# Loading the down stage of an expert layer in half buffers, on one Trainium2 core

## The chip, the core and the metric

The kernel runs on one core of a Trainium2 chip. A core has a matrix engine (TensorE, PE in the profile), a vector engine (VectorE, DVE), an activation engine (ScalarE, ACT), a general engine (GpSimd, POOL) and a queue engine (SyncE, SP) that issues transfers. Engines run their own instruction streams and meet at semaphores. Sixteen DMA engines move data for all of them. The metric is the device time in microseconds (us) of one execution, less is better.

## What is computed

One layer of a bidirectional encoder is applied to two sequences, A with 512 tokens and B with 256, of width 1024, with shared weights: a mixer (differential attention and an mLSTM, both projected from one input product), then an expert layer (PEER), then a gated projection of a side input, then a final norm. The change is in the expert layer and touches nothing that it computes:

```python
xf = rms_norm(x)                       # tokens x 1024
q = xf @ wq                            # 8 heads, two halves of 128
s1, s2 = q_half1 @ keys1, q_half2 @ keys2
v1, i1 = top_k(s1, 16);  v2, i2 = top_k(s2, 16)
sc, ci = top_k(v1[:, :, None] + v2[:, None, :], 16)      # 16 of 256 pairs
idx = i1[ci // 16] * 128 + i2[ci % 16]                   # one of 16384 experts
g = softmax(sc)
a = einsum('td,tkd->tk', xf, u[idx])                     # 128 experts a token
out = einsum('tk,tkd->td', gelu(a) * g, v[idx])
```

`u` and `v` have 16384 rows of 1024 float32 numbers, 64 MB each.

## The kernel before

**Two ways to the same sum.** For the two tiles of 128 tokens of sequence B the kernel follows the reference: POOL gathers row k of each token's experts from `u` (one *row* of this text is 128 gathered rows of 4 KB, one for each partition), DVE forms the dot product with the token (step "dot", L1632), and after gelu and gate (step "coef") POOL gathers from `v` and DVE adds the weighted row (step "row", L1647). That is 256 dots and 256 rows. The gathers (L646) go in that order into a ring of `u_rows` buffers, of which four are used from the up stage on, so a gather waits for the use of the one four before it.

For the four tiles of sequence A (512 tokens, `DTOK`) it is cheaper to compute all 16384 experts. They are taken in 128 blocks (`NK`) of 128 experts.

**The up stage** (128 blocks). SP loads block n of `u` transposed (L550, 512 KB, four buffers), ACT casts it to bf16 (L1208), DVE makes the rest that the cast dropped (`split_u`, L1542, two blocks ahead of PE), PE multiplies in 24 matmuls (L950), ACT takes the gelu (L1275) and stores it in the scratch `scr_gelu` (L1277). Beside it the gates are made dense. For each of the four tiles, the search (top 16 of the keys and pairs) runs on DVE; at the tile's first block PE turns its tables (L970), and in 16 units of 8 tokens DVE builds one-hot matrices (L1706 to L1710), PE multiplies them (L962) and ACT evacuates (L1286). After four units ACT stores the gates in the scratch `scr_g` (L1291, 2 MB).

A plan in plain Python says which steps DVE does at which block n (`plan_up`). Tile t has its units spread over `TILE_SLOTS` blocks from block 14 on, the search for tile t+1 runs beside tile t, and dots (the list `sparse`) fill in: about one a block, two a block in the last tile, which has no search beside it. At block n DVE does `split_u(n + 2)` first, then tables, builds, and then the listed steps in order. What is left of the list goes over to the down stage, two steps a block.

**The down stage** (128 blocks in 32 groups of `GRP` = 4). SP loads for a group 16 KB of each partition of `v` (`load_v`, 2 MB), the stored gelu values and the gates (`load_weights`, 1 MB each). Each of the three has two buffers of a group. For block n: ACT casts `v` (L1313, four blocks ahead) and DVE makes its rest (L1739, three ahead); DVE multiplies gelu and gates (`weigh`, L1729, two ahead, in place in `af`), ACT casts the product (L1318), DVE makes its rest (`split_product`, L1734), PE does 24 matmuls into all eight banks (L995), and DVE does its two rows.

SP's instructions stand in one queue: a wait holds all behind it. The queue behind the last block of `u` is: v of group 0, (all of `u` split) v of group 1, (all gates and gelus of the first groups stored) weights of groups 0 and 1, two blocks of a later stage's weights, and then for each group g from 2: v after split 4g-4 of v, and the weights after split 4g-4 of the product.

Of the kernel before, what the change touches and what calls it, by code (L numbers as in the profile page):

```python
# [31 lines left out]
NT = 6  # L32
TOK = NT * P
H = 4
# [8 lines left out]
NK = 128  # L43
# [26 lines left out]
ONCE = {"gates_done": 2, "gates_copied": 2, "gate_abs": 1, "gate_exp": 1, "gate_ln": 1, "rows_done": 1,  # L70
# [82 lines left out]
TILE_SLOTS = 28  # L153
# [7 lines left out]
def plan_up(dots):  # L161
# [10 lines left out]
    for t in range(ND):  # L172
# [10 lines left out]
        if t + 1 < ND:  # L183
            at[n0 + TILE_SLOTS - 1] += [("scale", 3 + t, 0)]
    return at, sparse
# [11 lines left out]
def hymba_layer(nc, x_a, x_b, pT_a, pT_b, norm_mix, w_in, gate_w, gate_b, conv_w, lambda_qk, attn_gain,  # L197
# [3 lines left out]
    with ctx:  # L201
# [245 lines left out]
        v_ready = [sem("v_ready0"), sem("v_ready1")]  # L447
        ga_ready = [sem("ga_ready0"), sem("ga_ready1")]
# [54 lines left out]
        def _(sp):  # L503
# [64 lines left out]
            sp.wait_ge(u_split, NK)  # L568
            load_v(1)
            for i in range(2):  # L570
                sp.wait_ge(g_out[i], 16 * PARTS // 2)
                sp.wait_ge(ga_out[i], 16 * GRP)
            load_weights(0)
            load_weights(1)
            for n in (2 * PER_SEQ, 2 * PER_SEQ + 1):
                load_block(n)
            for g in range(2, NGRP):
                load_v(g)
                if g == 2:
                    for i in range(2):  # L580
                        sp.wait_ge(ga_out[i], 16 * NK // 2)
                load_weights(g)
# [110 lines left out]
        def _(pe):  # L693
# [63 lines left out]
            def mixing_slots(s):  # L757
# [32 lines left out]
                def qk_transposes(u):  # L790
                    pe.wait_ge(q["rope_done"], u + 1)
# [98 lines left out]
            def queries(s):  # L890
# [6 lines left out]
                def score(h):  # L897
                    pe.wait_ge(q["pq_copied"], h + 1)
# [7 lines left out]
                for h in range(2 * PH):  # L906
# [3 lines left out]
                    if h >= 2:  # L910
                        pe.wait_ge(q["pq_copied"], h - 1)
# [106 lines left out]
        def _(act):  # L1018
# [50 lines left out]
            def columns(s):  # L1069
                q, t0, nt = Q[s], FIRST_TILE[s], TILES[s]  # L1070
                for c in range(2 * H):
                    act.wait_ge(q["conv_done"], c + 1)
# [745 lines left out]
```

## Time and profile before

| | us |
|---|---|
| median of 3 runs | 2637.7 (2620.75 to 2647.01) |
| profiled execution, its own time | 2638.31 |
| span of that execution | 2636.6 |
| PE busy | 2319.6 |
| DVE busy | 1853.5 |
| ACT busy | 786.5 |
| POOL busy | 773.7 |

The span is the time from the first to the last instruction, and the execution's own time adds what lies around it. Busy time is time in which an engine works at something; matmuls are pipelined and their ends are modelled. DMA has no line of busy time; its share is the mean over the 16 DMA engines. The granted clock of TensorE is given as a fraction of full speed. "Idle before" is the time that an engine stood still just before an instruction, and the arrow names what it waited for last.

### The profile page before, as it was taken

The numbers are of one execution on the slowest core, as the hardware profiler recorded it, in microseconds if no ns is written. First come the engines' busy times: TensorE is split into PE (matmuls) and PEld (weight loads), VectorE is DVE, ScalarE is ACT, GpSimd is POOL, SyncE is SP. The second block draws the span as 40 slices with busy tenths as digits, with TensorE's granted clock in tenths as the row PEclk, the third lists the DMA queues.
The fourth block names the chain that finished last, engine by engine and source line by source line (L and its number), as shares of the span: only waits on it lengthen the run. The fifth ranks groups of instructions, "written<-read, shape, count | busy, mean of one in ns | idle before, by whom it ended". The sixth has DMA issues, their size and how long they took to land.

```text
span 2636.6 us, 27146 instructions
## 1 busy us (share of the span) xinstructions
PE 2319.6 (88%) x9992; PEld 1138.0 (43%) x9992; DVE 1853.5 (70%) x3509; ACT 786.5 (30%) x1218; POOL 773.7 (29%) x616
## 2 busy tenths in 40 slices
PE   6989998887899889999998999688888889798796
PEld 4446643445355335454454454233333333333342
DVE  2350197778646789999999987677677777777512
ACT  3241112117022234444444544222222222222211
POOL 0000101211656013223232444344344444444100
PEclk9989998988999989999999999899989999999898
DMA  4323313223879548687777999998989999899401
GB/s 159 128 77 119 132 65 111 74 83 122 292 248 365 185 145 309 235 316 279 279 275 266 333 365 369 360 349 305 339 298 349 319 331 325 323 332 326 147 8 48
DMA packets 238932, 625.40 MB, mean 237 GB/s; under 512 B 17616, under 2 KB 83536, under 8 KB 231632
## 3 DMA queue, kind: packets, MB, share of 16 engines
q1 hardware_dynamic: 141424, 275.49, 29.9%
q0 software_dynamic: 75776, 274.76, 29.2%
q10 hardware_dynamic: 21600, 73.41, 7.1%
q8 instruction: 80, 1.31, 0.2%
q14 instruction: 52, 0.43, 0.0%
HBM read 547.05 MB, written 76.55 MB: 237 GB/s over the span
## 4 chain that ended last, share of the span: by engine, by line
DVE 34%; PE 32%; DMA 26%; issue 3%; ACT 2%; POOL 2%; SPq 1%; DVEq 0%; ACTq 0%
PE ps L709 20%; DMA arena<-scr_gates 16%; DVE arena L1632 5%; DVE arena L1542 4%; DMA arena<-peer_v,pk 4%; DMA arena<-peer_u,pk 4%; DVE arena L1647 3%; PE ps L810 3%; DVE arena L1739 3%; DVE arena L1710 2%; PE ps L995 2%; PE ps L950 2%; DVE pk L1568 2%; DVE pk L1565 2%; POOL arena L646 2%
## 5 line engine op out<-in xcount | busy, mean ns | idle before, releaser
L995 PE MATMUL ps<-arena 128*128 128x512 bf16 x3072 | 709.7, 395 | 134.9 <-DVE arena L1734 134.9
L950 PE MATMUL ps<-arena 128*128 128x512 bf16 x3072 | 688.9, 384 | 24.0 <-DVE arena L1542 17.6
L646 POOL DMA_INDIRECT arena<-peer_u,pk x256 | 361.3, 1411 | 692.0 <-DVE pk L1632 627.2
L709 PE MATMUL ps<-arena 128*128 128x512 f32 (+2 forms) x1552 | 551.3, 513 | 6.2 <-ACT arena L1168 2.5
L995 PEld LDWEIGHTS ps<-arena 128*128 128x128 bf16 x3072 | 308.0, 101 | 536.6 <-DVE arena L1739 121.8
L646 POOL DMA_INDIRECT arena<-peer_v,pk x256 | 362.2, 1415 | 478.2 <-DVE arena L1647 446.1
L950 PEld LDWEIGHTS ps<-arena 128*128 128x128 bf16 x3072 | 300.2, 99 | 384.2 <-DVE arena L1542 23.8
L709 PEld LDWEIGHTS ps<-arena 128*128 128x128 f32 x1552 | 285.7, 193 | 253.2 <-issue 237.0
L1647 DVE SCALAR_TENSOR_TENSOR arena<-arena,pk 128x1024 f32<-128x1024 f32 x256 | 328.2, 1282 | 77.3 <-DMA arena<-peer_v,pk 67.9
L1632 DVE CUSTOM_DVE_ANT_0 arena<-arena 128x1024 f32<-128x1024 f32 x256 | 308.1, 1219 | 90.6 <-DMA arena<-peer_u,pk 89.4
L1313 ACT ACTIVATE arena<-arena 128x1024 bf16<-128x1024 f32 x128 | 134.3, 1051 | 544.5 <-DMA arena<-peer_v 441.5
L1729 DVE TENSOR_TENSOR arena<-arena 128x512 f32<-128x512 f32 x128 | 87.7, 686 | 119.5 <-DMA arena<-scr_gates 119.5
L1275 ACT ACTIVATE arena<-ps 128x512 f32<-128x512 f32 x128 | 76.4, 597 | 315.8 <-PE ps L950 296.7
L1542 DVE TENSOR_TENSOR arena<-arena 128x1024 bf16<-128x1024 f32 x128 | 156.0, 1220 | 18.3 <-ACT arena L1208 18.1
L1739 DVE TENSOR_TENSOR arena<-arena 128x1024 bf16<-128x1024 f32 x128 | 155.8, 1218 | 8.4 <-ACT arena L1313 8.4
L1208 ACT ACTIVATE arena<-arena 128x1024 bf16<-128x1024 f32 x128 | 135.5, 1060 | 55.3 <-ACT arena L1275 25.9
L1286 ACT ACTIVATE arena<-ps 128x512 f32<-128x512 f32 x128 | 126.0, 1089 | 50.2 <-PE ps L962 48.1
L629 POOL TENSOR_SCALAR_AFFINE_SELECT arena<-arena 128x128 f32<-128x128 f32 x48 | 20.8, 453 | 353.3 <-ACT arena L1090 352.9
L810 PE MATMUL ps<-arena 128*128 128x512 f32 x216 | 109.9, 632 | 14.9 <-ACT small L1076 14.9
L1318 ACT ACTIVATE arena<-arena 128x512 bf16<-128x512 f32 x128 | 79.3, 620 | 77.9 <-DVE arena L1729 77.5
L1734 DVE TENSOR_TENSOR arena<-arena 128x512 bf16<-128x512 f32 x128 | 87.5, 684 | 10.3 <-ACT arena L1318 10.3
L962 PE MATMUL ps<-arena 128*128 128x128 bf16 x1024 | 71.7, 222 | 20.7 <-DVE arena L1710 20.7
(170 smaller groups left out, 1675.4 us busy)
## 6 DMA issues: line engine op xcount, KB each, us to landing
arena<-uT SPq DMA_DIRECT2D x128, 512.0 KB, 5.5
arena<-peer_v SPq DMA_DIRECT2D x32, 2048.0 KB, 19.4
scr_gelu<-arena ACTq DMA_DIRECT2D x128, 256.0 KB, 5.0
scr_gates<-arena ACTq DMA_DIRECT2D x16, 2048.0 KB, 11.5
arena<-scr_gelu SPq DMA_DIRECT2D x32, 1024.0 KB, 9.7
arena<-scr_gates SPq DMA_DIRECT2D x32, 1024.0 KB, 17.2
arena<-w_in SPq DMA_DIRECT2D x14, 2048.0 KB, 8.1
arena<-peer_wq SPq DMA_DIRECT2D x8, 2048.0 KB, 10.9
```

The lines of the kernel that those rows point to most:

```text
L646: g.indirect_dma_start(out=u_rows[place], out_offset=None, in_=peer_u if r < NS * NSLOT else peer_v, in_offset=bass.IndirectOffsetOnAxis(a ...
L709: mm = nc.tensor.matmul(out, lhs(c), rhs(c), start=(c == 0), stop=(c == n - 1))
L810: nc.tensor.matmul(ps[:, 6 + grp % 2, :], hT[s][:, c, t * P:(t + 1) * P], W[:, n % 2, c, :], start=(c == 0), stop=False)
L950: mm = nc.tensor.matmul(ps[:, n % 2, :], w[n % 4][:, c, :], x[:, c, :], start=(c == 0 and w is uh and x is xh), stop=(c == DC - 1 and w is ...
L995: mm = nc.tensor.matmul(ps[:, 2 * t + half, :], abf[b][:, pa, k, t * P:(t + 1) * P], vbf[b][:, pv, k, half * 512:half * 512 + 512], start= ...
L1208: a.activation(uh[n % 4], uf[:, n % 4].rearrange("p (c n) -> p c n", c=DC), ACT.Copy).then_inc(uh_done, 1)
L1286: ins = a.activation(gst[p % 2][:, :, at:at + 4].rearrange("p k t -> p t k"), ps[:, 2 + 2 * (u % 2) + b, :].rearrange("p (t k) -> p t k", ...
L1313: a.activation(vbf[b][:, 0, k], vf[b][:, k], ACT.Copy).then_inc(vh_done, 1)
L1542: v.tensor_tensor(ul[n % 4], x, uh[n % 4], ALU.subtract).then_inc(u_split, 1)
L1632: v.tensor_tensor_reduce(x, x, xn[:, i], 1.0, 0.0, ALU.mult, ALU.add, dots[:, i, k:k + 1]).then_inc(row_used, 1)
L1647: v.scalar_tensor_tensor(x, u_rows[place], coef[:, i, k:k + 1], x, ALU.mult, ALU.add).then_inc(row_used, 1)
L1739: v.tensor_tensor(vbf[b][:, 1, k], vf[b][:, k], vbf[b][:, 0, k], ALU.subtract).then_inc(vl_done, 1)
```

## The change

`TILE_SLOTS` goes from 28 to 27. The last unit of gates falls at block 120 instead of 124, and the blocks 122 to 126 lie behind the last tile; the plan puts three steps of the list at each.

The loads of `v` and of the gelu values are cut in two blocks each, every half with its own semaphore (`v_ready[h % 4]`, `a_ready[h % 4]`), so there are four half buffers of each in the same space. The gates are still loaded by the group, and wait for the products of the group before (`weighed`) and not for their split. The queue of SP is written in a new order, at the start and for each group.

Ten semaphores of the mixer, which each sequence had for itself, are used by both, and the waits of A count from what B has left. That is the same edit at all ten places; one stands here.

```diff
-TILE_SLOTS = 28
+TILE_SLOTS = 27
...
+    for n in range(FIRST + ND * TILE_SLOTS, NK - 1):
+        at[n] += take(sparse, 3)
     return at, sparse
...
-            def load_v(g):
+            def load_v(h):
+                if h >= 4:
+                    sp.wait_ge(vl_done, 2 * (h - 3))
+                k = 2 * (h % 2)
+                sp.dma_start(vf[h // 2 % 2][:, k:k + 2], v_blocks[:, 2 * h:2 * h + 2, :]).then_inc(v_ready[h % 4], 16)
+
+            def load_a(h):
+                if h >= 4:
+                    sp.wait_ge(act_done, 2 * (h - 3))
+                k = 2 * (h % 2)
+                sp.dma_start(af[h // 2 % 2][:, k:k + 2], scr_a[2 * h:2 * h + 2].rearrange("k p n -> p k n")).then_inc(a_ready[h % 4], 16)
+
+            def load_gates(g):
                 if g >= 2:
-                    sp.wait_ge(vl_done, GRP * (g - 1))
-                sp.dma_start(vf[g % 2], v_blocks[:, g * GRP:(g + 1) * GRP, :]).then_inc(v_ready[g % 2], 16)
-
-            def load_weights(g):
-                if g >= 2:
-                    sp.wait_ge(act_done, GRP * (g - 1))
-                b = g % 2
-                sp.dma_start(af[b], scr_a[g * GRP:(g + 1) * GRP].rearrange("k p n -> p k n")).then_inc(ga_ready[b], 16)
-                sp.dma_start(gf[b], scr_g[:, :, g * GRP:(g + 1) * GRP].rearrange("s p k n -> p s (k n)")).then_inc(ga_ready[b], 16)
+                    sp.wait_ge(weighed, GRP * (g - 1))
+                sp.dma_start(gf[g % 2], scr_g[:, :, g * GRP:(g + 1) * GRP].rearrange("s p k n -> p s (k n)")).then_inc(gates_in[g % 2], 16)
...
             load_v(0)
-            sp.wait_ge(u_split, NK)
             load_v(1)
+            sp.wait_ge(best_ready, NT)
+            for i in range(2):
+                sp.wait_ge(ga_out[i], 16 * GRP)
+            for h in range(4):
+                load_a(h)
             for i in range(2):
                 sp.wait_ge(g_out[i], 16 * PARTS // 2)
-                sp.wait_ge(ga_out[i], 16 * GRP)
-            load_weights(0)
-            load_weights(1)
+            sp.wait_ge(g_mm, UNITS)
+            load_gates(0)
+            load_gates(1)
+            sp.wait_ge(u_split, NK)
+            load_v(2)
+            load_v(3)
...
             for g in range(2, NGRP):
-                load_v(g)
...
-                load_weights(g)
+                load_v(2 * g)
+                load_a(2 * g)
+                load_gates(g)
+                load_v(2 * g + 1)
+                load_a(2 * g + 1)
...
-                if k == 0:
-                    act.wait_ge(v_ready[b], 16 * (n // GRP // 2 + 1))
+                if n % 2 == 0:
+                    act.wait_ge(v_ready[n // 2 % 4], 16 * (n // 8 + 1))
...
-                        pe.wait_ge(q["silu_done"], 2 * H)
+                        pe.wait_ge(q["silu_done"], ONCE["silu_done"] * (s == "A") + 2 * H)
```

**SP, behind the last load of `u`** (L550 before, L554 now). `peer_v` is the load of v, `scr_gelu` that of the gelu values, `scr_gates` that of the gates, `ple_w_gate` a later stage's weights; the names in brackets are the semaphores waited for. Before:

```order
L550 DMA arena<-uT 128x1024 [waits u_split] x124
L555 DMA arena<-peer_v 128x4096 [waits score_out1_A,score_out0_A,ps_copied_A]
L555 DMA arena<-peer_v 128x4096 [waits u_split]
L561 DMA arena<-scr_gelu 128x4x512 [waits g_out1,ga_out1,ga_out0,g_out0]
L562 DMA arena<-scr_gates 128x16x128
L561 DMA arena<-scr_gelu 128x4x512
L562 DMA arena<-scr_gates 128x16x128
L507 DMA arena<-ple_w_gate 128x8x512 [waits pq_done_A] x2
L555 DMA arena<-peer_v 128x4096 [waits vl_done]
L561 DMA arena<-scr_gelu 128x4x512 [waits act_done,ga_out1,ga_out0]
L562 DMA arena<-scr_gates 128x16x128
```

Now:

```order
L560 DMA arena<-peer_v 128x2048 [waits score_out1_A,score_out0_A,ps_copied_A]
L560 DMA arena<-peer_v 128x2048
L566 DMA arena<-scr_gelu 128x2x512 [waits ga_out1,ga_out0,best_ready]
L566 DMA arena<-scr_gelu 128x2x512 x3
L571 DMA arena<-scr_gates 128x16x128 [waits g_mm,g_out1,g_out0]
L571 DMA arena<-scr_gates 128x16x128
L560 DMA arena<-peer_v 128x2048 [waits u_split]
L560 DMA arena<-peer_v 128x2048
L511 DMA arena<-ple_w_gate 128x8x512 [waits pq_done_A] x2
L560 DMA arena<-peer_v 128x2048 [waits vl_done,ga_out1,ga_out0]
L566 DMA arena<-scr_gelu 128x2x512 [waits act_done]
L571 DMA arena<-scr_gates 128x16x128 [waits weighed]
```

The gelu values and gates of the first two groups now stand ahead of the wait for all of `u`; from group 2 on the gates are behind the first half of the gelu values.

**DVE, from the split of block 126 or 127 of `u` into the down stage** (L1542 before, L1560 now, is the split; L1647 and L1665 are rows, L1739 and L1759 splits of v, L1729 and L1749 products, L1734 and L1754 splits of products). Before:

```order
L1542 TENSOR_TENSOR arena<-arena 128x1024
L1632 ISA arena,pk<-arena 128x1024
L1632 ISA pk 128x1
L1635 MEMSET small 128x2
L1638 TENSOR_TENSOR pk<-pk 128x128
L1739 TENSOR_TENSOR arena<-arena 128x1024 x3
L1729 TENSOR_TENSOR arena<-arena 128x512 x3
L1739 TENSOR_TENSOR arena<-arena 128x1024
L1734 TENSOR_TENSOR arena<-arena 128x512
```

Now:

```order
L1560 TENSOR_TENSOR arena<-arena 128x1024
L1665 SCALAR_TENSOR_TENSOR arena<-arena,pk 128x1024 x3
L1560 TENSOR_TENSOR arena<-arena 128x1024
L1665 SCALAR_TENSOR_TENSOR arena<-arena,pk 128x1024 x6
L1759 TENSOR_TENSOR arena<-arena 128x1024 x3
L1749 TENSOR_TENSOR arena<-arena 128x512 x3
L1759 TENSOR_TENSOR arena<-arena 128x1024
L1754 TENSOR_TENSOR arena<-arena 128x512
```

Behind the last split of `u` stood one dot and the end of the dots; now six rows stand there, and three more ahead of that split.

## Rows read from the trace of the kernel before

**Rows 1.** Page, busy us of each engine (share of the span) and instructions.

```profile
PE 2319.6 (88%) x9992; PEld 1138.0 (43%) x9992; DVE 1853.5 (70%) x3509; ACT 786.5 (30%) x1218; POOL 773.7 (29%) x616
```

**Rows 2.** Page, the chain that ended last, share of the span by line.

```profile
PE ps L709 20%; DMA arena<-scr_gates 16%; DVE arena L1632 5%; DVE arena L1542 4%; DMA arena<-peer_v,pk 4%; DMA arena<-peer_u,pk 4%; DVE arena L1647 3%; PE ps L810 3%; DVE arena L1739 3%; DVE arena L1710 2%; PE ps L995 2%; PE ps L950 2%; DVE pk L1568 2%; DVE pk L1565 2%; POOL arena L646 2%
```

**Rows 3.** Busy time by stretch: length, busy (count), clock, DMA share, GB/s.

```profile
1301.00:1471.60 170.60, 163.55 (x935) 81.58 (x933) 167.05 (x369) 78.34 (x91) 50.65 (x32) 0.98 0.77 278
1471.60:1642.60 171.00, 170.71 (x982) 85.15 (x979) 135.64 (x207) 77.19 (x91) 81.16 (x55) 1.00 0.97 364
...
1662.00:1709.40 47.40, 39.81 (x164) 17.01 (x165) 34.30 (x36) 11.54 (x16) 22.25 (x14) 0.88 1.00 369
1709.40:2433.80 724.40, 621.32 (x2695) 269.76 (x2693) 547.40 (x564) 175.57 (x223) 317.74 (x227) 0.94 0.91 327
2433.80:2487.20 53.40, 48.60 (x217) 21.24 (x215) 32.41 (x34) 7.14 (x10) 15.97 (x11) 0.97 0.62 207
```

**Rows 4.** Groups of 1709.4 to 2433.8: busy, mean ns | idle before, releasers.

```profile
L995 PE MATMUL ps<-arena 128*128 128x512 bf16 x2695 | 622.0, 395 | 103.1 <-DVE arena L1734 103.1
...
L1647 DVE SCALAR_TENSOR_TENSOR arena<-arena,pk 128x1024 f32<-128x1024 f32 x228 | 292.3, 1282 | 72.2 <-DMA arena<-peer_v,pk 63.9 <-DVE arena L1647 0.5
...
L1729 DVE TENSOR_TENSOR arena<-arena 128x512 f32<-128x512 f32 x112 | 76.9, 686 | 104.8 <-DMA arena<-scr_gates 104.8
```

**Rows 5.** Timeline of SP's queue: start, us, line (gate loads of groups 3, 4, 31).

```profile
1709.41 0.51 SPq L562 DMA_DIRECT2D arena<-scr_gates  x1
...
1734.12 0.51 SPq L562 DMA_DIRECT2D arena<-scr_gates  x1
...
2433.80 0.51 SPq L562 DMA_DIRECT2D arena<-scr_gates  x1
```

**Rows 6.** Timeline of DVE, products of three blocks of one group.

```profile
1731.27 0.68 DVE L1729 TENSOR_TENSOR arena<-arena 128x512 f32<-128x512 f32 x1
...
1736.20 0.68 DVE L1729 TENSOR_TENSOR arena<-arena 128x512 f32<-128x512 f32 x1
...
1751.28 0.69 DVE L1729 TENSOR_TENSOR arena<-arena 128x512 f32<-128x512 f32 x1 [4.13 <-DMA arena<-scr_gates]
```

**Rows 7.** Page, DMA issues: engine, count, KB each, median us to landing.

```profile
arena<-peer_v SPq DMA_DIRECT2D x32, 2048.0 KB, 19.4
...
arena<-scr_gates SPq DMA_DIRECT2D x32, 1024.0 KB, 17.2
...
arena<-peer_v,pk POOLq DMA_INDIRECT x256, 8.7
```

**Rows 8.** Timeline of PE: table turn, last up blocks, first and later groups.

```profile
1471.57 0.49 PE L970 MATMUL ps<-ident,pk 128*128 128x128 f32 x3
...
1632.05 10.52 PE L950 MATMUL ps<-arena 128*128 128x512 bf16 x48
1662.12 22.97 PE L995 MATMUL ps<-arena 128*128 128x512 bf16 x96 [19.54 <-DVE arena L1734]
...
1728.92 20.88 PE L995 MATMUL ps<-arena 128*128 128x512 bf16 x96 [2.90 <-DVE arena L1734]
```

**Rows 9.** Timeline of DVE, end of the up stage, start of the down stage.

```profile
1633.27 1.22 DVE L1542 TENSOR_TENSOR arena<-arena 128x1024 bf16<-128x1024 f32 x1
...
1644.83 3.49 DVE L1739 TENSOR_TENSOR arena<-arena 128x1024 bf16<-128x1024 f32 x3 [8.41 <-ACT arena L1313]
1658.33 1.90 DVE L1729 TENSOR_TENSOR arena<-arena 128x512 f32<-128x512 f32 x3 [10.01 <-DMA arena<-scr_gates]
...
1661.28 0.69 DVE L1734 TENSOR_TENSOR arena<-arena 128x512 bf16<-128x512 f32 x1
```

**Rows 10.** Timeline of POOL: two gathers that nothing holds.

```profile
1498.23 1.98 POOL L646 DMA_INDIRECT arena<-peer_u,pk  x1 [0.30 <-issue]
1500.51 1.99 POOL L646 DMA_INDIRECT arena<-peer_u,pk  x1 [0.31 <-issue]
```

**Rows 11.** Busy time of one group, columns as in rows 3.

```profile
1734.10:1759.10 25.00, 20.94 (x90) 9.05 (x89) 19.42 (x21) 6.23 (x9) 10.66 (x8) 0.93 0.94 337
```

More of the change, by code:

```diff
@@ L69 @@
 NORM_TILES = {"mixB": 2, "mixA": 4, "ffnB": 2, "ffnA": 4, "ple": 6, "fin": 6}
-ONCE = {"gates_done": 2, "gates_copied": 2, "gate_abs": 1, "gate_exp": 1, "gate_ln": 1, "rows_done": 1,
+ONCE = {"conv_done": 8, "silu_done": 8, "ps_done": 16, "pq_copied": 16, "nm_done": 8, "mem_squared": 8, "rope_done": 4,
+        "gates_done": 2, "gates_copied": 2, "gate_abs": 1, "gate_exp": 1, "gate_ln": 1, "rows_done": 1,
         "cols_trans": 1, "cols_done": 2, "cvar": 2, "crstd": 2, "pads_made": 3}
@@ L446, in hymba_layer @@
         g_out = [sem("g_out0"), sem("g_out1")]
-        v_ready = [sem("v_ready0"), sem("v_ready1")]
-        ga_ready = [sem("ga_ready0"), sem("ga_ready1")]
+        v_ready = [sem(f"v_ready{i}") for i in range(4)]
+        a_ready = [sem(f"a_ready{i}") for i in range(4)]
+        gates_in = [sem("gates_in0"), sem("gates_in1")]
         vh_done, vl_done = sem("vh_done"), sem("vl_done")
@@ L567, in _ @@
             load_v(0)
-            sp.wait_ge(u_split, NK)
             load_v(1)
+            sp.wait_ge(best_ready, NT)
[3 more added lines that the diff above has]
+                load_a(h)
             for i in range(2):
                 sp.wait_ge(g_out[i], 16 * PARTS // 2)
-                sp.wait_ge(ga_out[i], 16 * GRP)
-            load_weights(0)
-            load_weights(1)
+            sp.wait_ge(g_mm, UNITS)
[4 more added lines that the diff above has]
+            load_v(3)
             for n in (2 * PER_SEQ, 2 * PER_SEQ + 1):
                 load_block(n)
+            for i in range(2):
+                sp.wait_ge(ga_out[i], 16 * NK // 2)
             for g in range(2, NGRP):
-                load_v(g)
-                if g == 2:
-                    for i in range(2):
-                        sp.wait_ge(ga_out[i], 16 * NK // 2)
-                load_weights(g)
+                load_v(2 * g)
[3 more added lines that the diff above has]
+                load_a(2 * g + 1)
             sp.wait_ge(act_done, NK)
@@ L790, in qk_transposes @@
                 def qk_transposes(u):
-                    pe.wait_ge(q["rope_done"], u + 1)
+                    pe.wait_ge(q["rope_done"], ONCE["rope_done"] * (s == "A") + u + 1)
                     if u >= 1:
@@ L897, in score @@
                 def score(h):
-                    pe.wait_ge(q["pq_copied"], h + 1)
+                    pe.wait_ge(q["pq_copied"], ONCE["pq_copied"] * (s == "A") + h + 1)
                     if h >= 2:
@@ L1122, in exps @@
                 def exps(m):
-                    act.wait_ge(q["nm_done"], m + 1)
+                    act.wait_ge(q["nm_done"], ONCE["nm_done"] * (s == "A") + m + 1)
                     if m >= 2:
@@ L1176, in take_scores @@
                 def take_scores(h):
-                    act.wait_ge(q["ps_done"], h + 1)
+                    act.wait_ge(q["ps_done"], ONCE["ps_done"] * (s == "A") + h + 1)
                     if h >= 2:
@@ L1187, in queries @@
                     if h >= 2:
-                        act.wait_ge(q["ps_done"], h - 1)
+                        act.wait_ge(q["ps_done"], ONCE["ps_done"] * (s == "A") + h - 1)
                     elif h == 0:
@@ L1431, in rotate @@
                     if u:
-                        dve.wait_ge(q["rope_done"], u)
+                        dve.wait_ge(q["rope_done"], ONCE["rope_done"] * (s == "A") + u)
                     v.tensor_tensor(rot[:, 0], x1, cos, ALU.mult)
@@ L1459, in mlstm_out @@
                     if m >= 2:
-                        dve.wait_ge(q["mem_squared"], m - 1)
+                        dve.wait_ge(q["mem_squared"], ONCE["mem_squared"] * (s == "A") + m - 1)
                     link(v.tensor_scalar(hs, num[:, 0, 0:P], rden[:, 0:1], None, ALU.mult))
@@ L1726, in weigh @@
                 if k == 0:
-                    dve.wait_ge(ga_ready[b], 32 * (n // GRP // 2 + 1))
+                    dve.wait_ge(gates_in[b], 16 * (n // GRP // 2 + 1))
+                if n % 2 == 0:
+                    dve.wait_ge(a_ready[n // 2 % 4], 16 * (n // 8 + 1))
                 x3 = af[b][:, k].rearrange("p (s n) -> p s n", s=PARTS)
```

8 lines of the change are left out of this document (4 added, 4 removed).

## Prediction

> **What bounds the kernel now.** The first view is the page's line of busy times, which says only that PE and DVE lead [rows 1]. The second is the chain of waits that ended last, summed by line: the largest DMA entry is the load of the gates, 16% of the span [rows 2]. These loads exist only in the down stage, so the third view is the busy time by stretch [rows 3]. The reader is to see four stretches there. A search tile of the up stage (28 blocks, three such tiles) takes 170.6 us with DVE busy 167.05 and PE 163.55: DVE leads, with little slack on PE. The last tile and what follows it (30 blocks, no search) takes 171.0 us with PE always busy and the DMA engines at a share of 0.97 and 364 GB/s. Then PE is idle for 19.5 us [rows 8]. The steady down stage, 724.4 us, has PE at 86%, DVE at 76%, and DMA at 0.91 and 327 GB/s.
>
> The fourth view is the queue of SP: from the gate load of group 3 to that of group 31 [rows 5] are 28 groups, so one group of four blocks takes 724.4/28 = **25.87 us**. What sets that? The DVE timeline of one group [rows 6] has its products 4.93 us apart as long as nothing is missing (1731.27 to 1736.20), so DVE alone would take 19.7 us for four; PE needs 20.9 for 96 matmuls [rows 8]. But the third product after the load waits: gates issued at 1734.12 [rows 5] are there at 1751.28, 17.2 us later, which is the median landing time [rows 7]. DVE is ready for that product after two blocks, about 10 us, and such a wait is 4.13 us even after its rows have come late. The wait sums to 104.8 us, and PE's own idle time in the stretch, 103.1, comes from it [rows 4]. So the down stage is bound by a load asked for too late, with the DMA engines close behind.
>
> **The order of loads (steady stage).** Before, the gates of group g were issued when block 4g-5 was split, and the product of block 4g runs two blocks ahead. Now SP issues the first half of the activations and then the gates once block 4g-7 is split. The semaphore named for the gates comes earlier still, but they stand in SP's queue behind the activations, whose wait decides. That is two blocks more: 20 us or more of DVE work against a landing time of 17.2. The second halves are needed four blocks after their issue as well, and so are both halves of the v rows. The copies on ACT, which run four blocks ahead and stand in front of the cast of the product, keep their distance. The gate wait should go. I count the extra issues of SP at nothing: a gate issue takes 0.51 us [rows 5] in a queue that mostly waits; if that were not so, five issues would still be under a tenth of a group.
>
> What is late next is the DMA system. A group moves 0.327 x 724.4 / 28 = 8.46 MB. One gathered row for each partition is 128 x 4 KB = 0.524 MB; ten rows move to the up stage (below), so 246 of 256 remain, 7.8 for a group where there were 8.14: 8.29 MB. At 327/0.91 = 359 GB/s for a full share and a share of 0.97, as in the last tile, that is 23.8 us. The gathers give the same from the other side: their ring of four buffers ran the 56 rows planned there in 171.0 us, 3.05 us a row, in a DMA system as full as this [rows 3], and 7.8 x 3.05 = 23.8. The bounds are 23.1 (a share of 1.00) and 25.87 (nothing gained). I take **24.3**, close to the row that resembles it most, a little above it because SP's loads now come in bursts of 2.5 and 1.5 MB where the last tile had 0.5 MB at a time: 28 x (25.87 - 24.3) = **-44 us**.
>
> The Trainium skill ("DMA: Bandwidth & Descriptors", Specifications) gives a limit of about 358 GB/s for HBM per core, by which a group could not go below 23.2 us. The rows went over it, 364 and 369 GB/s in [rows 3], so the measurement decides, and the sum does not use the limit.
>
> The first eight blocks took 47.4 us (group 3's load less the first matmul), with 4.2 MB of late weights beside them. I leave them at that. The last eight, after group 31's load, took 53.4; at the new pace they take 48.6: **-4.8**.
>
> **27 blocks a tile.** Each search tile now has one block less: PE loses 5.2 us of work (half of 10.52 in [rows 8]), DVE one split and one dot, about 2.3. DVE leads there, so a tile falls from 170.6 to between 164.8 (DVE's work alone) and 168.3 (its idle time kept). I take 167.3, and the last tile starts 10 us earlier, at 1461.6. It gives this back: 33 blocks remain instead of 30, 171.0 + 15.6 = 186.6 us for PE, so the nominal end of the up stage is 1648.2 against 1642.6.
>
> But in the five slots behind the last tile three rows are planned a slot, fifteen where two slots had carried three steps before. Between the split of block 124 and that of block 127 stand eight rows, and behind the latter six more, ahead of the first DVE work of the down stage. Before, the split of block 127 began 161.7 us after the tile began (1633.27 less 1471.57), 27 slots. So now DVE starts slot 122 at 1461.6 + 161.7 = 1623.3, and eight rows at 3.05 bring it to 1647.7, the split to 1648.9. PE wants it at 1643.0, so PE waits 5.9 us and the up stage ends at 1654.1. Six more rows and that split hold DVE until 1667.2. Then come three splits of v, three products, a fourth split and the first split product, without waits 3.49 + (1661.28 + 0.69 - 1658.33) = 7.1 us [rows 9]: first matmul at 1674.3 where it was 1662.1 [rows 8]. That is **+12.2 us**. Bounds: at 2.28 us a row, the spacing of POOL's gathers when nothing holds them [rows 10], PE isn't late and DVE is done at 1656.4: +1.4. At 3.39 (47.4 us for 14 gathers, the stretch with the fullest DMA system in [rows 3]): +16.9.
>
> The gates no longer count here. The landing of their last store, and the loads behind it, held DVE for 10.0 us [rows 9]; that store goes out four blocks earlier, and the loads have landed before DVE comes. That gain is real but the rows cover it: where DVE waited for gates it now works off rows. The ten rows come back in the lower row count of the down stage, already in the 8.29 MB.
>
> The semaphores shared by both sequences change a compared number, not a wait; the split waits add an instruction to DVE and ACT each two blocks, nothing beside 25 us. No compute is added.
>
> **Sum.** +12.2 - 44 - 4.8 = -36.6. The profiled execution took 2638.3, so 2602; the median of the runs is 2637.7, 0.6 lower, so the same sum holds for it. One per cent, 26 us, is about what can be told from no change.
>
> **Rivals.**
> *Everything overlaps.* Rows at POOL's pace at the boundary (+1.4), groups at 23.4 us (-69), -4.8: 2566. For it: eight blocks ran in 47.4 us even with the 4.2 MB of weights beside them, 23.7 for four. Against it: four buffers hold the gathers to their landing time.
>
> *The DMA system is the bound already.* A share of 0.91 may be all that this mix gives in long stretches; the groups stay at 25.9 and the boundary costs its 12: 2650. Groups at 25 give about 2624. For it: a good group, 25.0 us with little waiting, has a share of 0.94 [rows 11], and the wait for gates would only turn into waits for rows. Against it: the last tile has the same 50:50 mix of gathers and plain loads and reaches 0.97. In the same class is the case that the earlier issue does nothing because each load lands later in a fuller queue.
>
> *Slower: the rows are starved.* SP now keeps up to 4 MB asked for, beside a ring of four rows. Each row's landing grows with that backlog, DVE works the rows in order, and its products queue behind them. The place is the row step in each block; the price is 3.39 us a row, as while SP's queue was full at the start of the down stage. 7.8 x 3.39 = 26.4 us a group, +16, and +17 at the boundary: 2671. It decides from about 3.3 us a row, where the rows cost more than the gate wait did. Against it: as soon as DVE slows, SP's waits hold its loads back, so the backlog limits itself. The Trainium skill ("DMA: Bandwidth & Descriptors", Queues, rings and completion order) has a rule behind this rival: each DMA engine goes round the queues that have work, a packet at a time, whoever issued it, so a fuller SP queue takes turns from the gathers. The 3.39 us row agrees with it.
>
> **Chances.** Forecast 0.52 (0.06 of it, groups above 24.7 us, within 1%), everything overlaps 0.14, bound already 0.22, starved 0.12. So faster 0.60, same 0.28, slower 0.12. The range goes from 2558 (groups at 23.1, boundary +2) to 2652, which takes in the third case and leaves out the starved one and a little below.
>
> **What would show it.** In the changed profile: the wait of the product for the gates near nothing, in place of 104.8; groups of 24.3 us and a DMA share of 0.95 or more in the steady stretch; idle time of DVE before the row step up from 72.2 to more than 100. The fourth table turn near 1461.6; PE idle some 6 us ahead of the last up blocks for the split of u; first down matmul near 1674, with DVE busy or waiting for rows, not for gates, ahead of it. Wrong if: the groups stay at 25 us with the gates' wait gone (bound already), gathers land in over 10.5 us where the median was 8.7 [rows 7] (starved), or PE starts the down stage before 1665.

## The result: 0.965 of the time before

The changed kernel takes 2539.0 us (median of 4 runs) against 2635.3 in the same sessions, a ratio of 0.965 (95% interval 0.962 to 0.968). The profiled execution took 2543.6 us, its span 2541.8. The forecast was 2602, range 2558 to 2652: the sign was right, the size was not; the gain is 96 us where 37 were forecast.

Busy time by stretch in the changed kernel, columns as in [rows 3]. The stretches are the last search tile, the last tile, the idle time of PE, the start, the steady stage and the end:

```profile
1295.10:1463.10 168.00, 158.52 (x907) 79.29 (x907) 164.75 (x365) 76.60 (x90) 49.84 (x32) 0.98 0.76 274
1463.10:1663.70 200.60, 188.82 (x1051) 92.59 (x1051) 152.35 (x223) 81.84 (x97) 91.42 (x66) 0.98 0.98 362
1663.70:1682.70 19.00, 0.04 (x2) 0.06 (x2) 11.13 (x12) 6.97 (x9) 3.76 (x4) 0.58 1.05 395
1682.70:1708.40 25.70, 25.70 (x110) 11.12 (x110) 23.21 (x25) 6.54 (x10) 13.29 (x9) 0.91 1.05 388
1708.40:2334.60 626.20, 594.21 (x2697) 262.00 (x2696) 536.27 (x556) 182.42 (x228) 291.13 (x219) 0.99 1.02 376
2334.60:2392.70 58.10, 58.02 (x269) 25.98 (x266) 40.75 (x44) 9.04 (x12) 19.68 (x14) 1.00 0.68 232
```

The steady stage is the whole story: 626.2 us where it was 724.4, at 376 GB/s and a DMA share of 1.02. (The share adds up the times of all packets, so over 1 it means that packets of one engine overlap in time.) Of the 98 us, 71 are idle time of PE (103.1 to 32.0) and 27 its busy time (622.0 to 594.7). The busy time fell with the clock: in the steady stage before, the granted clock fell to the lower of its two levels, 1.2 GHz, 19 times, 89 us in all, and now 3 times, 14 us in all. It can be seen at the start too: PE stands for 19.0 us, and in the 25.7 us behind that it is always busy, at a mean clock of 0.91. The groups of that stretch, columns as in [rows 4]:

```profile
L1013 PE MATMUL ps<-arena 128*128 128x512 bf16 x2697 | 594.7, 381 | 32.0 <-DVE arena L1754 31.2
...
L1665 DVE SCALAR_TENSOR_TENSOR arena<-arena,pk 128x1024 f32<-128x1024 f32 x220 | 282.1, 1282 | 86.9 <-DMA arena<-peer_v,pk 81.6
...
L1749 DVE TENSOR_TENSOR arena<-arena 128x512 f32<-128x512 f32 x112 | 76.7, 685 | 0.0
```

DVE no longer waits for the gates at all (104.8 us before), and is idle a little longer before the row step: 86.9 us where it was 72.2. The gate loads of groups 3 and 31 in SP's queue answer [rows 5]: 28 groups in 626.1 us, **22.36 us each**.

```profile
1708.44 0.47 SPq L571 DMA_DIRECT2D arena<-scr_gates  x1
...
2334.56 0.47 SPq L571 DMA_DIRECT2D arena<-scr_gates  x1
```

The landing times (columns as in [rows 7]) are shorter for the gates, and the same for a row:

```profile
arena<-peer_v SPq DMA_DIRECT2D x64, 1024.0 KB, 15.3
...
arena<-scr_gates SPq DMA_DIRECT2D x32, 1024.0 KB, 12.8
...
arena<-peer_v,pk POOLq DMA_INDIRECT x256, 8.9
```

At the boundary, timelines of PE (table turn of the last tile, last up blocks, first down block), of DVE (the last dots, the last split of `u`, the last row ahead of the down stage, the first split product) and of SP's queue:

```profile
1463.15 0.55 PE L988 MATMUL ps<-ident,pk 128*128 128x128 f32 x3 [0.35 <-DVE pk L1635]
...
1645.55 12.52 PE L968 MATMUL ps<-arena 128*128 128x512 bf16 x48 [7.11 <-DVE arena L1560]
...
1682.67 17.69 PE L1013 MATMUL ps<-arena 128*128 128x512 bf16 x71 [18.96 <-DVE arena L1754]
```

```profile
1638.94 1.22 DVE L1650 CUSTOM_DVE_ANT_0 arena<-arena 128x1024 f32<-128x1024 f32 x1 [8.02 <-DMA arena<-peer_u,pk]
...
1657.09 1.22 DVE L1560 TENSOR_TENSOR arena<-arena 128x1024 bf16<-128x1024 f32 x1
...
1669.01 1.28 DVE L1665 SCALAR_TENSOR_TENSOR arena<-arena,pk 128x1024 f32<-128x1024 f32 x1 [0.36 <-DMA arena<-peer_v,pk]
...
1681.84 0.69 DVE L1754 TENSOR_TENSOR arena<-arena 128x512 bf16<-128x512 f32 x1 [5.19 <-ACT arena L1336]
```

```profile
1624.01 1.21 SPq L560 DMA_DIRECT2D arena<-peer_v  x2
1625.33 2.91 SPq L566 DMA_DIRECT2D arena<-scr_gelu  x4
```

SP asks for v and gelu values of the first groups, 4.2 MB, at 1624 to 1628; from 1631 on a dot waits 8.02 us for its row. The four gathers issued from 1623.5 to 1631.2 landed after 15.4 to 17.9 us, the next one, of 1640.4, after 9.2. PE waits 7.11 us for the split of `u`, DVE works rows until 1670.3, and the first down matmul is at 1682.67 instead of 1662.12. The boundary lost what was forecast, and more.

SP's loads were not alone. ACT issues the last store of gates, 2 MB, at 1625.09, into the same stretch. What each queue moved from 1628 to 1636 (packets, MB, share of 16 engines; q10 has ACT's stores, q1 SP's loads, q0 POOL's gathers):

```profile
q10 hardware_dynamic: 100, 1.62, 47.3%
q1 hardware_dynamic: 164, 1.06, 37.7%
q0 software_dynamic: 115, 0.46, 15.7%
```

The gathers moved 15% of 3.15 MB, at 393 GB/s in all; from 1612 to 1622 they had moved 2.01 of 3.41 MB, at 341 GB/s.

### The profile page after: what moved, and what is told of

The parts are those of the page before. It is cut to its first block, busy times and chain, and to the rows that moved or that the text cites. A ratio compares the mean times of both kernels' runs of the same rounds, so it can differ in the third digit from the quotient of the medians.

```text
span 2541.8 us, 27272 instructions
## 1 busy us (share of the span) xinstructions
PE 2285.8 (90%) x9992; PEld 1128.1 (44%) x9992; DVE 1852.3 (73%) x3509; ACT 787.8 (31%) x1218; POOL 758.3 (30%) x616
## 4 chain that ended last, share of the span: by engine, by line
DVE 35%; PE 33%; DMA 21%; issue 4%; POOL 3%; ACT 3%; SPq 1%; DVEq 0%; ACTq 0%
PE ps L727 20%; DMA arena<-peer_v,pk 14%; DVE arena L1650 5%; DVE arena L1560 4%; PE ps L1013 4%; DVE arena L1665 4%; POOL arena L664 3%; DMA arena<-peer_u,pk 3%; PE ps L828 3%; DVE arena L1728 3%; DMA arena<-peer_v 2%; DVE pk L1586 2%; DVE pk L1583 2%; PE ps L968 2%; DVE arena L1759 2%
## 5 line engine op out<-in xcount | busy, mean ns | idle before, releaser
L1013 PE MATMUL ps<-arena 128*128 128x512 bf16 x3072 | 678.0, 382 | 51.0 <-DVE arena L1754 50.2
L968 PE MATMUL ps<-arena 128*128 128x512 bf16 x3072 | 687.4, 383 | 31.4 <-DVE arena L1560 24.7
L664 POOL DMA_INDIRECT arena<-peer_u,pk x256 | 368.0, 1437 | 686.6 <-DVE pk L1650 621.3
L1013 PEld LDWEIGHTS ps<-arena 128*128 128x128 bf16 x3072 | 299.2, 98 | 429.8 <-DVE arena L1759 45.4
L968 PEld LDWEIGHTS ps<-arena 128*128 128x128 bf16 x3072 | 299.6, 99 | 390.6 <-DVE arena L1560 31.9
L664 POOL DMA_INDIRECT arena<-peer_v,pk x256 | 340.2, 1329 | 401.4 <-DVE arena L1665 364.6
L1665 DVE SCALAR_TENSOR_TENSOR arena<-arena,pk 128x1024 f32<-128x1024 f32 x256 | 328.3, 1282 | 99.9 <-DMA arena<-peer_v,pk 93.7
L1560 DVE TENSOR_TENSOR arena<-arena 128x1024 bf16<-128x1024 f32 x128 | 156.1, 1220 | 17.4 <-ACT arena L1226 17.2
L1759 DVE TENSOR_TENSOR arena<-arena 128x1024 bf16<-128x1024 f32 x128 | 155.8, 1218 | 0.0
L1754 DVE TENSOR_TENSOR arena<-arena 128x512 bf16<-128x512 f32 x128 | 87.6, 685 | 8.5 <-ACT arena L1336 8.5
L980 PEld LDWEIGHTS ps<-arena 128*128 128x128 bf16 x1024 | 65.0, 99 | 51.3 <-DVE arena L1728 39.3
```

What stands on the lines that cost most here:

```text
L664: g.indirect_dma_start(out=u_rows[place], out_offset=None, in_=peer_u if r < NS * NSLOT else peer_v, in_offset=bass.IndirectOffsetOnAxis(a ...
L968: mm = nc.tensor.matmul(ps[:, n % 2, :], w[n % 4][:, c, :], x[:, c, :], start=(c == 0 and w is uh and x is xh), stop=(c == DC - 1 and w is ...
L980: mm = nc.tensor.matmul(ps[:, 2 + 2 * (u % 2) + i // 4, (i % 4) * P:(i % 4 + 1) * P], oh[:, u % 2, 0, i // 2, :, i % 2], oh[:, u % 2, 2 + ...
L1013: mm = nc.tensor.matmul(ps[:, 2 * t + half, :], abf[b][:, pa, k, t * P:(t + 1) * P], vbf[b][:, pv, k, half * 512:half * 512 + 512], start= ...
L1560: v.tensor_tensor(ul[n % 4], x, uh[n % 4], ALU.subtract).then_inc(u_split, 1)
L1665: v.scalar_tensor_tensor(x, u_rows[place], coef[:, i, k:k + 1], x, ALU.mult, ALU.add).then_inc(row_used, 1)
```

## Experiments

Each kernel is the changed one (or the one named) with the edit shown. "Blocks" is the count of products that DVE made from 1720 to 2300 us, a stretch that lies in the steady stage of every kernel: 580 x 4 / blocks is the time of a group. Idle times, in us, are those of that stretch too. Ratios are to the kernel before in the same sessions, with their 95% interval; it took 2629.5 us beside e1 to e4, 2632.1 beside e5 to e8 and 2630.0 beside e9 and e10. "Late" gates are asked for as before the change, "early" ones sooner; e7 and the changed kernel have 27 blocks a tile, the others 28.

| kernel | loads of v and gelu | gates | row buffers | blocks | idle for gates | idle for rows | median us, ratio |
|---|---|---|---|---|---|---|---|
| before | whole group | late | 4 | 89 | 88.1 | 51.9 | 2635 |
| e3 | whole group | early | 4 | 93 | 0 | 125.2 | 2604, 0.990 (0.988 to 0.993) |
| e4 | halves | late | 4 | 96 | 11.2 | 92.2 | 2576, 0.979 (0.977 to 0.982) |
| e1 | halves | early | 4 | 102 | 0 | 79.3 | 2536, 0.964 (0.961 to 0.966) |
| e9 | whole group | late | 6 | 91 | 130.1 | under 9.7 | 2624, 0.997 (0.995 to 1.000) |
| e8 | whole group | early | 6 | 107 | 0 | 1.6 | 2509, 0.954 (0.951 to 0.957) |
| changed | halves | early | 4 | 104 | 0 | 73.9 | 2539, 0.965 (0.962 to 0.968) |
| e7 | halves | early | 6 | 107 | 0.8 | under 11.5 | 2510, 0.954 (0.951 to 0.957) |

"Halves" stands for two things that no run took apart: each load is half as large, and the first half of a group is asked for two blocks sooner, for its buffer is free sooner. The places in SP's queue differ a little too: with early gates and halves (e1) the gates stand behind the first half of the gelu values, with early gates and whole groups (e3) ahead of the gelu values.

### The tiles and the boundary: e1, e2

e1 takes the tiles back:

```diff
-TILE_SLOTS = 27
+TILE_SLOTS = 28
...
-    for n in range(FIRST + ND * TILE_SLOTS, NK - 1):
-        at[n] += take(sparse, 3)
```

> The changed kernel with 28 blocks a tile and no steps planned behind the last tile, as before; only the loads of the down stage are changed. My theory (the steady gain is the gates asked for in time, the boundary a loss by the rows planned behind the last tile): groups of 22.4 us as in the changed kernel, first down matmul near 1655 to 1662 instead of 1682.7, so about 2520 us (0.957 of before). Rival (the 27 blocks a tile and the rows moved ahead carry part of the gain): groups near 23.0 and 2545 or more. Rival (my forecast's limit on the DMA system was right and the changed profile lucky): groups of 24, 2590.

Measured: 2535.5 us, 0.9636 (0.9609 to 0.9663), the same as the changed kernel's 0.965. First down matmul at 1662.05, groups of (2331.85 - 1690.78)/28 = 22.9 us. So the new loads carry the whole gain. The forecast of 2520 missed: the groups take 22.9 us, as the rival had it, and not 22.4. The rows moved ahead do shorten a group, and cost as much at the boundary.

The shared semaphores are in all of these kernels, and no run takes them out. The traces leave nothing to them: the last tile of e1 begins at 1470.96, before the change at 1471.57, and from the last down matmul to the end of the span it is 149 us both before the change and behind it.

e2 keeps 27 blocks a tile and leaves the rows to the down stage:

```diff
-        at[n] += take(sparse, 3)
+        at[n] += take(sparse, 1)
```

> The changed kernel with one step instead of three in each of the five slots behind the last tile: all dots are done there, no rows. My theory (eight rows ahead of the last split of u, and six behind it, hold DVE): the last up blocks do not wait for the split of u, the up stage ends near 1649, first down matmul near 1660, groups 22.5 with ten more rows in them: about 2522 us. Rival (the burst of 4.2 MB asked for at once holds the few dots too, however few they are): first matmul at 1672 or later, 2532.

Measured: 2543.9 us, 0.968 (0.966 to 0.971). The first matmul (timeline of PE) and the steady stage (columns as in [rows 3]) of e2:

```profile
1663.52 33.39 PE L1013 MATMUL ps<-arena 128*128 128x512 bf16 x144 [15.65 <-DVE arena L1754]
```

```profile
1690.80:2328.10 637.30, 590.66 (x2693) 259.80 (x2692) 546.02 (x564) 181.94 (x228) 303.79 (x227) 1.00 1.02 376
```

The start of the down stage is 19 us earlier than in the changed kernel, as my theory has it, and nothing is won: the groups take 22.76 us instead of 22.36. Per row it is nearly the same price, 22.36/7.8 = 2.87 and 22.76/8.14 = 2.80 us. What the ten rows cost at the boundary comes back in the steady stage, so what counts is how many rows are left to gather, hardly where they stand. The forecast of 2522 missed this.

### Gates or halves: e3, e4

e3 (on e1) loads v and the gelu values by the group again, with the gates still early (the loops alone are shown):

```diff
-                load_v(2 * g)
-                load_a(2 * g)
-                load_gates(g)
-                load_v(2 * g + 1)
-                load_a(2 * g + 1)
+                load_v(g)
+                load_gates(g)
+                load_a(g)
```

> 28 blocks a tile; v and gelu values loaded by the group of four blocks, as before, into two buffers; only the gates are asked for earlier (ahead of the gelu values in SP's queue, behind the products of the group before). My theory (the late gates are the cause): most of the gain is here already; the gelu values, still asked for ten us ahead with 9.7 us to land, become the next wait, groups of 23.0 to 24.0, 2550 to 2575 us. Rival (the half buffers are what counts, since they keep more loads in flight): groups stay at 25 or more, 2610 to 2640.

e4 (on e1) keeps the halves and asks for the gates as late as before:

```diff
-                    sp.wait_ge(weighed, GRP * (g - 1))
+                    sp.wait_ge(act_done, GRP * (g - 1))
...
                 load_v(2 * g)
                 load_a(2 * g)
-                load_gates(g)
                 load_v(2 * g + 1)
                 load_a(2 * g + 1)
+                load_gates(g)
```

> 28 blocks a tile; v and gelu values in half buffers as in the changed kernel, but the gates last in each group's loads and behind the split of the group before, as before. My theory: the gate wait is as long as before or longer, groups of 25.5 to 26.5, 2625 to 2650 us. Rival (the half buffers count): groups of 22.5 to 24, 2530 to 2580.

Measured: e3 2604.2 us, 0.990 (0.988 to 0.993); e4 2576.0 us, 0.979 (0.977 to 0.982). Both theories of mine fell. The rival, that the halves count, came near in e3 (groups of 24.98 us where it had 25 or more) and was met in e4. The steady stretches, columns as in [rows 3] and [rows 4], of e3:

```profile
1689.90:2389.20 699.30, 614.00 (x2681) 267.19 (x2680) 545.73 (x564) 183.75 (x224) 320.41 (x228) 0.95 0.95 339
```

```profile
L1657 DVE SCALAR_TENSOR_TENSOR arena<-arena,pk 128x1024 f32<-128x1024 f32 x227 | 290.9, 1282 | 153.6 <-DMA arena<-peer_v,pk 146.0 <-DVE arena L1657 0.5
```

and of e4:

```profile
1709.70:2381.90 672.20, 607.27 (x2700) 265.88 (x2698) 546.94 (x564) 180.09 (x224) 320.08 (x227) 0.97 0.97 352
```

```profile
L1663 DVE SCALAR_TENSOR_TENSOR arena<-arena,pk 128x1024 f32<-128x1024 f32 x228 | 292.1, 1281 | 113.4 <-DMA arena<-peer_v,pk 106.8
...
L1747 DVE TENSOR_TENSOR arena<-arena 128x512 f32<-128x512 f32 x112 | 76.7, 684 | 11.9 <-DMA arena<-scr_gates 11.8
```

In e3 the wait for the gates is gone altogether, and the groups still take 24.98 us: the wait stands at the row step now, 153.6 us where it was 72.2. In e4 the gates are released where they were before, yet their wait is 11.9 us in all: they land after 15.2 us instead of 17.2, and the rows hold DVE back somewhat longer, so it comes later to the product. Late gates cost 40 us even so (e4 against e1, 2576.0 and 2535.5), and part of that shows as a wait for rows: 106.8 us where the same stage of e1 has 87.6. Neither the gates nor the halves alone are the cause; a second limit stands behind the first. The waits put it at the gathers, and the next runs test that.

### The ring of gathers: e5 to e9

e5 and e7 (on e2) change the number of buffers that the gathers from v turn through, three and six for four:

```diff
-        b = min(range(3 if r < early else 6 if r < wide else 4), key=lambda n: last[n])
+        b = min(range(3 if r < early else 6 if r < wide else 4 if r < NS * NSLOT else 3), key=lambda n: last[n])
```

```diff
+        b = min(range(3 if r < early else 6 if r < wide else 4 if r < NS * NSLOT + 2 else 6), key=lambda n: last[n])
...
+        v_rows = u_rows[:4] + [view(W_AT + 4096, D), view(W_AT + 4096 + D, D)]
...
+            sp.wait_ge(row_used, 2 * NS * NSLOT)
+            load_block(2 * PER_SEQ + 1)
...
```

The two new buffers lie in the space of a later stage's second weight block, whose load (2 MB) moves behind the last row.

> The kernel of e2 (27 blocks a tile, no rows in the up stage, groups of 22.76 us) with three buffers in place of four for the gathers from v. Theory 1 (the steady stage is bound by the bytes that the DMA engines move, 376 GB/s at a share of 1.02): one gather less in flight shortens the landing of the others, groups of 22.8 to 23.8, 2545 to 2575 us. Theory 2 (it is bound by the landing time of a row times the depth of the ring): a row costs a third more, 3.73 us for 2.80, groups of 29 to 30, 2720 to 2760 us.

> The kernel of e2 with six buffers for the gathers from v (two in the space of a later stage's second weight block, whose load moves behind the last row). Theory 1 (bytes): the DMA engines are full already, each gather lands later, groups of 22.4 to 22.8, 2535 to 2545 us. Theory 2 (ring depth): rows no longer late, groups fall to PE's 20.9 to 21.3, 2490 to 2500.

Measured: e5 2707.1 us, 1.030 (1.026 to 1.033); e7 2509.8 us, 0.954 (0.951 to 0.957). The stretch from 1720 to 2300 of e5, its row step and its gathers (columns as in [rows 3], [rows 4], [rows 7]), then of e7:

```profile
1720.00:2300.00 580.00, 473.98 (x1950) 201.82 (x1988) 398.07 (x412) 138.61 (x165) 222.45 (x166) 0.91 0.87 300
```

```profile
L1665 DVE SCALAR_TENSOR_TENSOR arena<-arena,pk 128x1024 f32<-128x1024 f32 x166 | 212.6, 1281 | 178.2 <-DMA arena<-peer_v,pk 174.1
```

```profile
arena<-peer_v,pk POOLq DMA_INDIRECT x166, 7.6
```

```profile
1720.00:2300.00 580.00, 555.82 (x2528) 250.83 (x2577) 520.20 (x538) 161.30 (x212) 361.22 (x217) 1.00 1.05 390
```

```profile
L1671 DVE SCALAR_TENSOR_TENSOR arena<-arena,pk 128x1024 f32<-128x1024 f32 x217 | 277.8, 1280 | 11.5
```

```profile
arena<-peer_v,pk POOLq DMA_INDIRECT x217, 9.8
```

Three buffers: 580/166 = 3.49 us a row, a landing of 7.6 us, DVE waiting 174 us for rows. Four (e2): 580/207 = 2.80 us and 8.9 us. A buffer comes round in 3 x 3.49 = 10.5 us and in 4 x 2.80 = 11.2 us. The traces show what that round trip is made of: in e2, on the mean, 8.7 us to landing, 0.7 until the row step takes it, 1.3 for the row, 0.5 until the next gather into that buffer; in e5 it is 7.5, 1.2, 1.3 and 0.5. So the round trip of a gather divided by the buffers sets the pace, and with one less in flight the trip gets shorter by 0.7 us only.

Six: 2.67 us a row, and DVE waits no more for rows. Here the ring is not the limit: of a round trip of 16 us a landed row lies 4.5 in its buffer until DVE takes it. e5 came out between its two theories, near the one of the ring (2707 for 2720 to 2760): the trip does shorten, but far too little to make up for a buffer. e7 did too (2510 for 2490 to 2500, with groups of 580 x 4/107 = 21.7 us).

e6 (on e2) leaves out the gate loads from group 2 on, and the waits for them, so its products there use old gates:

```diff
                 load_a(2 * g)
-                load_gates(g)
                 load_v(2 * g + 1)
...
```

> The kernel of e2 without the loads of the gates from group 2 on (left out: the products there use stale gates); a group moves 1.05 MB of 8.5 less, and the rest is as it was. Theory 1 (bytes): groups fall from 22.76 to PE's own 20.9 to 21.3, about 2495 us. Theory 2 (ring depth): rows land somewhat sooner, groups of 22 to 22.8, 2520 to 2545.

Measured: 2502.5 us, 0.951 (0.948 to 0.954), with 109 blocks in the stretch. Its row step and gathers:

```profile
L1664 DVE SCALAR_TENSOR_TENSOR arena<-arena,pk 128x1024 f32<-128x1024 f32 x221 | 283.2, 1282 | 49.5 <-DMA arena<-peer_v,pk 39.1 <-DVE arena L1664 0.5
```

```profile
arena<-peer_v,pk POOLq DMA_INDIRECT x222, 7.4
```

With an eighth fewer bytes a gather lands in 7.4 us for 8.9, the groups fall to 580 x 4/109 = 21.3 us, and the ring of four is fast enough. By its groups this is what the theory of bytes had, and the shorter landing is what the theory of the ring had. Both fit together if bytes count because they lengthen the trip. A deeper ring bought nearly the same as fewer bytes: e7 lies 122 us below the kernel before, e6 130.

e8 (on e3) has whole groups, early gates and six buffers; e9 is e8 with late gates. Their edits are those of e7 and of e4.

> The kernel of e3 (whole groups of v and gelu values, gates early, groups of 24.98 us, DVE waiting 153.6 us for rows) with six buffers for the gathers from v. Theory (large bursts of SP's loads hold back a ring of four, and the DMA engines then run dry between bursts; half buffers cure the bursts): a deeper ring rides over them as well, groups of 22.8 to 23.6, 2540 to 2565 us. Rival (the row wait is not what half buffers changed; the late gelu values are): groups stay near 24.9, 2600.

> Whole groups of v and gelu values and late gates, as before the change, 28 blocks a tile, with six buffers for the gathers from v: the kernel of e8 with the gates last in SP's queue, behind the split of the group before. Theory (two limits stand one behind the other: the late gates, which cost only as long as rows do not, and the ring of four): the gate wait returns and is longer, for the deeper ring makes the gates land later, 20 us and more; groups of 25.5 to 28, 2620 to 2680 us. Rival (the ring of four was the only limit, and the gate wait of the kernel before was cover for it): groups of 22 to 23.5, 2510 to 2550 us.

Measured: 2509.0 and 2623.6 us, 0.954 (0.951 to 0.957) and 0.997 (0.995 to 1.000). The row step and the product of e9 (columns as in [rows 4]), and its gate loads' landing:

```profile
L1663 DVE SCALAR_TENSOR_TENSOR arena<-arena,pk 128x1024 f32<-128x1024 f32 x183 | 234.6, 1282 | 9.7
...
L1747 DVE TENSOR_TENSOR arena<-arena 128x512 f32<-128x512 f32 x91 | 62.5, 686 | 130.1 <-DMA arena<-scr_gates 130.1
```

```profile
arena<-scr_gates SPq DMA_DIRECT2D x23, 1024.0 KB, 17.2
```

The same two buffers are worth 6 us with late gates and 95 us with early ones (2604 to 2509). With six buffers the halves gain nothing that could be seen: e7 with them, e8 without, 2509.8 and 2509.0, and 107 blocks in the stretch in both (e7 has 27 blocks a tile, so the pair differs in that too). In e8 DVE's product waits 46.9 us for gelu values; in e7 the split of the product waits 47.2 us for ACT's cast. PE loses some 20 us to either. e8 came out better than its theory (2540 to 2565), e9 as its theory had it. Only the size of the gate landing in e9 was forecast wrong: 17.2 us as before, not the 20 and more, which e7 and e8 have (21.7 and 21.2). A reason that fits, and that was not tested: while DVE waits for gates no new gathers are issued, and e9 moved 330 GB/s where e7 and e8 moved 390.

### The best of them: e10

e10 (on e7) lets ACT cast the product ahead of the later v:

```diff
-                if n + 4 < NK:
-                    cast_v(n + 4)
                 cast_product(n)
+                if n + 4 < NK:
+                    cast_v(n + 4)
```

> The kernel of e7 (2509.8 us) with ACT casting the product of block n ahead of v of block n+4; in e7 the product waits 47 us in 580 behind a cast whose v is late, and the first product 4.5 us. Theory (the steady stage of e7 is bound by bytes, 390 GB/s): groups stay near 22.0, only the start of the down stage comes some 5 us sooner, 2503 to 2508 us. Rival (that wait is what keeps PE at 96%): groups of 21.2, 2480 to 2490 us.

Measured: 2508.7 us, 0.9535 (0.950 to 0.957), not told apart from e7; the first down matmul came at 1663.8 for 1670.6, the stretch has 107 blocks as in e7 and DMA at 390 GB/s in both. The wait of 47.2 us for the cast is gone, and in its place the product waits 46.3 us for gates, which now land after 24.9 us where it was 21.7. So the order of the casts was not what held the groups; this speaks for the theory, that the bytes do. e7, e8 and e10 all lie some 30 us below the changed kernel. With PE busy for 96% of the stretch and the DMA engines at a share of 1.05, little is left there.

## The prediction, step by step

- **The gates are asked for too late, and the new order mends it: right.** 104.8 us of waiting became none; DVE's idle time before the row step rose from 72.2 to 86.9, and not to over 100 as forecast.
- **What is late next, 24.3 us a group: wrong, and this is the step that failed.** The steady stage gave 98 us where 44 were forecast, 54 of the 59 us missing (the boundary, 8 worse, and the two ends, 12 better, nearly cancel). The forecast took its ceiling from the last tile of the up stage: a DMA share of 0.97 and 3.05 us a row "in a DMA system as full as this". But PE was busy for 170.71 of the 171.0 us of that tile [rows 3]: two rows were planned a block, and PE set the pace of the blocks. DVE did wait 28 us for rows in that tile, but this never reached PE. It was a demand, read as a capacity. The same ring of four ran at 2.82 and 2.80 us a row in e1 and e2, and the same mix of transfers at 376 GB/s and a share of 1.02, with six buffers at 390. The agreement of the two derivations (23.8 both) was no support: both were the same stretch seen from two sides. The lower bound, 23.1, rested on 359 GB/s for a full share, and failed too, for the share is no scale of capacity: it goes over 1 (1.02, and 1.05 in e7), and a full share would be 359 GB/s by the stage before (327 at 0.91), 345 by e5 (300 at 0.87) and 371 by e7 (390 at 1.05).
- **The ring as a limit: half seen.** The forecast named the landing time of rows as the bound of the last rival, and e5 and e7 show that the round trip over four buffers is the second limit. The rival itself, starved rows at 3.39 us, did not come in the steady stage: the median landing went from 8.7 to 8.9. It did come for 15 us at the boundary, where four gathers took 15.4 to 17.9 us. There SP's 4.2 MB met ACT's store of 2 MB; the forecast named that store as one that goes out earlier, and did not count what it moves. In e1 SP asks for the same 4.2 MB at 1611.75, ahead of the last store, and its gathers of that moment land after 10.9 to 13.2 us. It was not a lack of bandwidth alone, for the engines moved 393 GB/s meanwhile. Turn-taking between queues, the rule of the Trainium skill ("DMA: Bandwidth & Descriptors", Queues, rings and completion order) quoted with it, fits: from 1628 to 1636 the three queues moved 100, 164 and 115 packets, and the gathers' packets were the smallest (4 KB each, SP's 6.5 KB and ACT's 16 KB on the mean). No run was made to test it.
- **The halves were costed at nothing beyond the order of loads: wrong.** e3 against e1 shows 69 us for them with a ring of four. With six buffers no gain of theirs was seen (e8, e7). Why they help a short ring, the traces tell in part. With 2 MB and 1 MB asked for at once DVE is idle 5.5 us a group before the row step, with halves 3.3 (e3 and e1). The median landing of a gather is nearly the same, 8.7 and 8.9 us, but the spread is not: from 1720 to 2300 one gather in ten took over 12.3 us in e3 and over 10.3 in e1. Whether that comes of the size of the loads or of the time at which they are asked for stays open.
- **27 blocks a tile: the right steps, two of them too cheap, and without worth.** Tiles of 168.0 (forecast 167.3), last tile from 1463.15 (1461.6), the split of block 127 at 1657.09 (1647.7), PE's wait 7.11 (5.9), first matmul at 1682.67 (1674.3): +20.6 for +12.2. The sum was 3.05 us a row, and the eight rows ahead of the split took 3.7 each (1627.43 to 1657.09): the loads and ACT's store of the same moment had not been counted against them. The six rows behind it took 2.0 each, 6 us less than forecast, which hides part of that error. The last 5 us are a wait for ACT's cast of the first product, which stood behind a late v (1681.84 above). That v was asked for at 1660.55, behind the last split of `u`, which the rows had delayed. e7 has the same wait and e10 mends it: its down stage starts 7 us sooner. e1 and e2 show that what the boundary costs comes back in the steady stage.
- **First and last eight blocks: left alone and -4.8 forecast, about -17 measured.** 20.6 - 98.2 leaves 17 of the 94.8 us of the span. Gate loads are now issued two blocks sooner, so the two ends have other borders than [rows 3], and only their sum can be compared: 47.4 + 53.4 before, 25.7 + 58.1 after.

## What to carry over

A rate measured in a stretch where another engine is busy all the time is that engine's pace, not the limit of the resource: look who sets the pace of a stretch before it serves as a ceiling. A ring of n buffers gives one item in a round trip divided by n; the row to look at is the landing time, its spread as well as its median, and the test is a run with one buffer less and one with two more. When two limits stand close together, each mended alone shows little (25 us in e3 and 6 in e9) and both together much (123 us in e8): no single undoing tells what a part is worth.

## What was not expected of the hardware

- One core's loads and gathers ran at 390 GB/s for 580 us (e7), above the 359 that a share of 0.91 at 327 GB/s seemed to allow. The Trainium skill ("HBM Reference", Specifications (TRN2)) tells that a core streaming alone measures well above the share of about 358 GB/s; these runs agree.
- A gather of 128 rows of 4 KB takes 7.4 to 10.2 us (medians from 1720 to 2300; the least in e6, the most in e8) to land with 3 to 6 buffers and the plain loads beside it, and one buffer less shortened that by 1.3 us in e5. With SP's 4.2 MB and ACT's 2 MB asked for at once, four gathers took 15.4 to 17.9 us.
